# Expert products of v one slot later, behind the attention head of the slot; a diagonal for each slot

### What is the reference?

```python
def expert_block(args):
    xb, eb, gb = args
    u = jnp.take(u_tab, eb, axis=0)
    act = jax.nn.gelu(jnp.einsum('cd,ced->ce', xb, u, preferred_element_type=jnp.float32), approximate=False)
    v = jnp.take(v_tab, eb, axis=0)
    out = jnp.einsum('ce,ced->cd', (gb * act).astype(v.dtype), v, preferred_element_type=jnp.float32)
    return out.astype(xb.dtype)
```

### Which lines change?

The v products of a quad move to the next slot, while the gathers of v stay where they are, so the plan has one more slot at its end, and the outputs' last stage moves by one slot. In a slot from SLOT0 on that has at most one head and neither a tile's first nor its last, TensorE does the quad last, and VectorE and ScalarE do their part of the head last. (Slots without any head count among these too.) The diagonals are made for one quad at a time, in four buffers, instead of for two quads in two buffers of twice the size. The first normalisation of a tile is a piece of its own, so that it stays where it was among the rest.

```diff
@@ -63,12 +63,12 @@
 
 
 def layout():
-    plan = [[] for _ in range(SLOT0 + UQ + LAG + 6)]
+    plan = [[] for _ in range(SLOT0 + UQ + LAG + 7)]
 
     def put(x, *piece):
         plan[x].append(piece)
 
-    for q in range(UQ + LAG):
+    for q in range(UQ + LAG + 1):
         put(SLOT0 + q, "quad", q)
     for i in range(TILES * NH):
         x = i if i < NH else SLOT0 + (i - NH) // 2 if i < 2 * NH else SLOT0 + NH // 2 + i - 2 * NH
@@ -84,6 +84,8 @@
             put(x, "turned", t)
             put(x if t > 1 else NH, "post", t - 1)
             put(x, "first", t)
+        if hd == HA + 1:
+            put(x, "half", t)
         put(x, "att", t, hd)
         if hd == NH - 1:
             put(x, "end", t)
@@ -126,13 +128,13 @@
         put(SLOT0 + 4 * n + 4, "gelu", n)
         put(SLOT0 + 4 * n + 6, "wq", n)
         put(SLOT0 + 4 * n + LAG - 3, "turn_w", n)
-        for half in range(2):
-            put(SLOT0 + 4 * n + 2 * half + LAG - 1, "diag", n, half)
+        for j in range(4):
+            put(SLOT0 + 4 * n + j + LAG - 1, "diag", n, j)
     for t in range(TILES):
         for i in range(3):
-            put(SLOT0 + (t + 1) * TILE_Q + LAG + (2 * i if t + 1 < TILES else i), "finish", t, i)
+            put(SLOT0 + (t + 1) * TILE_Q + LAG + 1 + (2 * i if t + 1 < TILES else i), "finish", t, i)
     for i in range(3):
-        put(SLOT0 + UQ + LAG + i, "finish", SAMPLE, i)
+        put(SLOT0 + UQ + LAG + 1 + i, "finish", SAMPLE, i)
     return plan
 
 
@@ -144,7 +146,7 @@
         "hidden": 2, "query": 1, "score": 1, "sample_turn_lists": 2}
 
 
-def tensor_order(pieces):
+def tensor_order(pieces, beside):
     head, rest, uses = [], [], 0
     for p in pieces:
         if p[0] in BIG and uses + USES[p[0]] <= 2 and not any(r[0] in ("turned", "post", "merged", "hidden") for r in pieces):
@@ -152,18 +154,30 @@
             uses += USES[p[0]]
         else:
             rest.append(p)
+    if beside:
+        rest.sort(key=lambda p: 1 if p[0] == "quad" else 0)
     return head + rest
 
 
 FIRST = {"quad": 0, "gelu": 1, "turn_w": 1, "wq": 1, "diag": 1, "index": 1, "square": 1}
 
 
-def other_order(pieces):
-    return sorted(pieces, key=lambda p: FIRST.get(p[0], 2))
-
-
-PE_PLAN = [tensor_order(pieces) for pieces in PLAN]
-PLAN = [other_order(pieces) for pieces in PLAN]
+ATT = ("first", "att", "end")
+
+
+def beside(x, pieces):
+
+    names = [p[0] for p in pieces]
+    return x >= SLOT0 and names.count("att") <= 1 and "first" not in names and "end" not in names
+
+
+def other_order(pieces, beside):
+
+    return sorted(pieces, key=lambda p: 3 if beside and p[0] in ATT else FIRST.get(p[0], 2))
+
+
+PE_PLAN = [tensor_order(pieces, beside(x, pieces)) for x, pieces in enumerate(PLAN)]
+PLAN = [other_order(pieces, beside(x, pieces)) for x, pieces in enumerate(PLAN)]
 
 MISC = {}
 for _pieces in PE_PLAN:
@@ -295,7 +309,7 @@
 
         U = [XS[:, (2 + j) * D:(3 + j) * D] for j in range(3)] + [Z[:, 0, 0:D]]
         V = [WR[:, (8 + j) * D:(9 + j) * D] for j in range(8)]
-        diag = [Z[:, j, QB:QB + 8 * R].rearrange("p (s c) -> p s c", s=8) for j in range(2)]
+        diag = [Z[:, j // 2, QB + j % 2 * 4 * R:QB + (j % 2 + 1) * 4 * R].rearrange("p (s c) -> p s c", s=4) for j in range(4)]
         eVu = [Z[:, t, 2 * D:2 * D + SLOTS].bitcast(u32) for t in range(2)]
         hbc = [WR[:, j * D:(j + 1) * D] for j in range(DEC)]
         junk, yjunk = O, [Z[:, c, VA:VA + CHUNK] for c in range(2)]
@@ -612,7 +626,7 @@
                         if q < UQ:
                             for j in range(QUAD):
                                 fetch_u(q * QUAD + j)
-                        if q >= LAG:
+                        if LAG <= q < UQ + LAG:
                             for j in range(QUAD):
                                 fetch_v((q - LAG) * QUAD + j)
 
@@ -685,7 +699,7 @@
                         n = at[0]
                         act.wait_ge(S["w"], n + 1)
                         if n >= 2:
-                            act.wait_ge(S["diag"], 2 * n - 2)
+                            act.wait_ge(S["diag"], 4 * n - 4)
                         regroup(wS[:, n % 2, :], gelus[:, n % 4, :], S["wS"])
                     elif stage == "gate":
                         c, m = at[0] // ALL, Z_ORDER[at[0] % ALL]
@@ -868,7 +882,7 @@
                 last.then_inc(S["sO"], 1)
 
             def quad(q):
-                v = q - LAG
+                v = q - LAG - 1
                 if not 0 <= v < UQ:
                     return
                 t = v // TILE_Q
@@ -898,7 +912,7 @@
                         if j % G == G - 1:
                             last.then_inc(S["v_used"], 1)
                     return
-                pe.wait_ge(S["diag"], v // 2 + 1)
+                pe.wait_ge(S["diag"], v + 1)
                 for first in range(0, QUAD, G):
                     for j in range(G):
                         s = QUAD * v + first + j
@@ -906,7 +920,7 @@
                     for c in range(2):
                         for j in range(G):
                             s = QUAD * v + first + j
-                            last = nc.tensor.matmul(b[c][R * j:R * j + R, :], diag[v // 2 % 2][:, s % 8, :],
+                            last = nc.tensor.matmul(b[c][R * j:R * j + R, :], diag[v % 4][:, s % 4, :],
                                                     V[V_AT[s]][:, c * CHUNK:(c + 1) * CHUNK],
                                                     start=False, stop=s % SLOTS >= SLOTS - G, skip_group_check=True)
                     last.then_inc(S["v_used"], 1)
@@ -1302,13 +1316,13 @@
                 V_.tensor_tensor(gelus[:, n % 4, :], gelus[:, n % 4, :], gate_all[:, n // PH % 2, h * TOPK:(h + 1) * TOPK], ALU.mult)\
                     .then_inc(S["w"], 1)
 
-            def diagonals(n, half):
-                m = 2 * n + half
+            def diagonals(n, j):
+                v = 4 * n + j
                 dve.wait_ge(S["wS"], n + 1)
-                if m >= 2:
-                    dve.wait_ge(S["v_used"], 8 * (m - 1) // G)
-                V_.tensor_tensor(diag[m % 2], idG[:, :].unsqueeze(1).to_broadcast([P, 8, R]),
-                                 wS[:, n % 2, 8 * half:8 * half + 8].unsqueeze(2).to_broadcast([P, 8, R]), ALU.mult)\
+                if v >= 4:
+                    dve.wait_ge(S["v_used"], QUAD * (v - 3) // G)
+                V_.tensor_tensor(diag[v % 4], idG[:, :].unsqueeze(1).to_broadcast([P, 4, R]),
+                                 wS[:, n % 2, 4 * j:4 * j + 4].unsqueeze(2).to_broadcast([P, 4, R]), ALU.mult)\
                     .then_inc(S["diag"], 1)
 
             for pieces in PLAN:
@@ -1333,10 +1347,10 @@
                         scored(at[0], 1)
                     elif stage == "att":
                         t, hd = at
-                        if hd == HA + 1:
-                            normalise(t, 0)
                         if hd + 2 < NH:
                             scored(t, hd + 2)
+                    elif stage == "half":
+                        normalise(at[0], 0)
                     elif stage == "end":
                         normalise(at[0], 1)
                     elif stage == "sample_qk":
```

### What does the profiler show before the change?

One profiled execution on the slowest core, in us unless ns is written; L12 is line 12 of the kernel. 1 busy time (PEld: TensorE's weight loads), 2 busy tenths in 40 slices (PEclk: granted clock), 3 DMA queues, 4 the chain that ended last, 5 costly groups with the idle time before them and its releaser, 6 DMA issues.

```text
span 2165.7 us, 19151 instructions
## 1 busy us (share of the span) xinstructions
PE 1474.1 (68%) x5562; PEld 699.2 (32%) x5562; DVE 1202.4 (56%) x3269; ACT 360.8 (17%) x894; POOL 1141.1 (53%) x1081
## 2 busy tenths in 40 slices
PE   6999879956667558665676666665666566544567
PEld 4444435535434224332222222222222233221111
DVE  2015450027765655565465468777877777876430
ACT  1002332112221212211111001122111112100000
POOL 2020000003354665566556677777777777767764
PEclk9999988876688788877798888888888888877779
DMA  9989961456599896899898999999999999999997
GB/s 322 373 297 376 331 219 63 151 204 213 196 347 362 308 369 242 308 332 334 300 332 305 397 407 406 387 370 383 409 400 391 393 391 361 372 403 369 387 378 297
DMA packets 230425, 713.83 MB, mean 330 GB/s; under 512 B 21336, under 2 KB 49912, under 8 KB 230296
## 3 DMA queue, kind: packets, MB, share of 16 engines
q0 software_dynamic: 166912, 612.40, 75.4%
q1 hardware_dynamic: 63408, 100.19, 13.3%
HBM read 707.99 MB, written 72.65 MB: 360 GB/s over the span
## 4 chain that ended last, share of the span: by engine, by line
PE 28%; issue 24%; DMA 18%; POOL 16%; DVE 10%; ACT 2%; SPq 1%; POOLq 0%; DVEq 0%; ACTq 0%
POOL WR L573 10%; DMA WR<-in_peer_v_dram,arena 9%; PE bank L804 6%; PE bank L909 6%; DMA XS<-in_peer_u_dram,e_all 5%; PE bank L923 5%; POOL XS L573 3%; DVE XS L1277 3%; POOL arena L573 3%; DMA arena<-in_peer_u_dram,e_all 2%; PE bank L1009 2%; PE bank L988 2%; PE bank L1029 1%; DMA WR<-out_dram 1%; PE bank L862 1%
## 5 line engine op out<-in xcount | busy, mean ns | idle before, releaser
L909 PE MATMUL bank<-WR,arena 128*64 128x512 f32 x2048 | 639.1, 769 | 554.4 <-DMA WR<-in_peer_v_dram,arena 553.9
L573 POOL DMA_INDIRECT XS<-in_peer_u_dram,e_all x384 | 433.4, 1129 | 569.0 <-DVE e_all L1259 220.7
L573 POOL DMA_INDIRECT WR<-in_peer_v_dram,arena x512 | 538.8, 1052 | 162.0 <-issue 154.3
L1277 DVE SCALAR_TENSOR_TENSOR XS<-XS,GT 128x1024 f32<-128x1024 f32 x384 | 462.5, 1223 | 191.2 <-DMA XS<-in_peer_u_dram,e_all 185.6
L909 PEld LDWEIGHTS bank<-WR,arena 128*64 128x64 f32 x2048 | 184.8, 173 | 961.6 <-issue 782.5
L923 PE MATMUL bank<-WR,XS 128*128 128x512 f32 x320 | 159.4, 657 | 20.3 <-ACT GT L693 19.0
L1277 DVE SCALAR_TENSOR_TENSOR arena<-arena,GT 128x1024 f32<-128x1024 f32 x128 | 157.0, 1226 | 20.4 <-DMA arena<-in_peer_u_dram,e_all 18.0
L573 POOL DMA_INDIRECT arena<-in_peer_u_dram,e_all x128 | 124.0, 969 | 42.6 <-issue 36.9
L640 ACT ACTIVATE XS<-bank 128x256 f32<-128x256 f32 (+1 forms) x90 | 36.0, 403 | 645.5 <-PE bank L1037 419.1
L804 PE MATMUL bank<-WR,XS 128*128 128x512 f32 x320 | 137.6, 592 | 0.6 <-ACT arena L631 0.6
L923 PEld LDWEIGHTS bank<-WR,XS 128*128 128x128 f32 x320 | 66.4, 213 | 101.5 <-issue 100.8
(11 more groups left out here) (192 smaller groups left out, 1675.3 us busy)
## 6 DMA issues: line engine op xcount, KB each, us to landing
out_dram<-in_cache_a_k_dram POOLq DMA_DIRECT2D x8, 4064.0 KB, 51.0
out_dram<-in_cache_a_v_dram POOLq DMA_DIRECT2D x8, 4064.0 KB, 49.9
GT<-in_w_peer_q_dram SPq DMA_DIRECT2D x17, 1024.0 KB, 7.0
WR<-in_w_in_dram SPq DMA_DIRECT2D x8, 2048.0 KB, 22.6
WR<-in_w_out_dram SPq DMA_DIRECT2D x6, 2048.0 KB, 10.4
WR<-in_peer_v_dram,arena POOLq DMA_INDIRECT x512, 6.6
WR<-in_w_branch_a_dram SPq DMA_DIRECT2D x6, 1024.0 KB, 6.9
WR<-in_w_branch_b_dram SPq DMA_DIRECT2D x6, 1024.0 KB, 9.0
```

Of the source, the lines that this page charges most:

```text
L573: nc.gpsimd.indirect_dma_start(dst, None, table, bass.IndirectOffsetOnAxis(ap=idx, axis=0))\
L909: last = nc.tensor.matmul(b[c][R * j:R * j + R, :], diag[v // 2 % 2][:, s % 8, :], V[V_AT[s]][:, c * CHUNK:(c + 1) * CHUNK], start=False, ...
L1277: V_.scalar_tensor_tensor(u, u, 1.0, hidden[q // TILE_Q], ALU.mult, ALU.mult, accum_out=dots[:, s // TOPK % 4, s % TOPK:s % TOPK + 1]).the ...
```

### How fast was the old version?

| what | value |
|---|---|
| median time | 2174.11 us (2159.33 to 2185.02) |
| profiled execution, time / span | 2167.45 us / 2165.7 us |
| TensorE busy | 68% |
| VectorE busy | 56% |
| ScalarE busy | 17% |
| GpSimd busy | 53% |
| moved by DMA | 713.83 MB, mean 330 GB/s |
| VectorE diagonals (L1310) | 64, 686 ns each |

### What was predicted before the run?

The prediction took a ring of waits through TensorE, VectorE and GpSimd to bound the slots, pausing gathers. Of 53 us unused DMA time, four fifths return: 2174 - 42 = 2132 us, 2100 to 2175 in 8 cases of 10.

### What happened to the run time?

The kernel now needs 3.8% less time.

The changed kernel takes 2092.85 us (median of 10 runs, 2076.28 to 2109.47), the kernel before 2171.36 us (10 runs): a ratio of 0.962, 95% interval 0.9583 to 0.9657. That is 78.5 us less. The ratio leaves out the longest run of the changed kernel, 2109.47 us, which counts as a slow run.

The account below looks back on a forecast made before the run.

Parts of the forecast that it names:

- a ring of waits: Slots shared by head and expert products: TensorE waits for v rows 209.6 us, VectorE for score 132.7, GpSimd for u products 118.9.
- the DMA time left unused: Four stretches from 800 to 1200 us: DMA engines' idle shares add to 53 us, of which four fifths, 42 us, return.
- the discount of one fifth: Part of the 53 us not expected back, for GpSimd's in-order issue and slots with a first or last head.
- The cap: The most that can come back, from DMA idle shares between 800 and 1200 us: 53 us.
- The saturated part behind: Behind 1300 us, where DMA is full (busy 1.01 from 1300 to 1400 us): nothing can be gained.
- The change breaks the ring twice: TensorE takes v rows asked for a slot earlier, after the head's work; VectorE and ScalarE do u products and retrieval before the head.
- The way to the other side: v buffers freed just before refill, so a late TensorE stalls GpSimd 0.3 us in 130 slots: 2213 us; slower by over 1%: 0.08.

### Why was the prediction right in kind and too small?

**The main cause.** In the kernel before, TensorE waited for the newest v rows ahead of the attention head and of the projections, and VectorE needed the results of those before it went on to its next u products, behind which GpSimd asks for the next rows. So a landing was waited for on the way to asking for more: a ring of waits. It did not bind in every slot: from 640 to 1300 us, some 44 slots, VectorE waited for a head's score 22 times and GpSimd for a u product 19 times. The change moves that wait off the way, and over quads 11 to 60 (a quad is the four u and four v tiles of one slot) the same 237 MB move at 380 GB/s instead of 337, in 623 instead of 703 us, and GpSimd is idle for 200 instead of 273 us. The wait alone does it: in a kernel with the v products a slot later and the old order, putting back nothing but TensorE's wait for the newest rows ahead of the head made these quads 694.1 us instead of 619.9, VectorE's wait for the score 132.5 us as it was before (132.7), and the whole kernel 2192 us, against 2101 without the wait and 2171 for the kernel before. TensorE's own speed is no rival: with the wait and without it TensorE was busy for 467.3 and 460.9 us of these quads, at a granted clock of 0.81 and 0.87.

**That the ring bound the kernel, and that it would open, was right.** The prediction named this ring and said that the change would open it. TensorE's wait for rows, VectorE's for the score and GpSimd's for the u products fell from 209.6, 132.7 and 118.9 us (640 to 1300 us) to 105.7, 10.0 and 45.8. The Trainium skill, page "DMA: Bandwidth & Descriptors", section "Anatomy of one DMA — SWDGE (gpsimd) path", says that any wait on a semaphore happens on the issuing engine's sequencer before dispatch, and the DMA engines just consume their queues; the trace agrees: from 1000 to 1100 us, where GpSimd stood still four times, for 1.3, 6.2, 6.0 and 12.8 us, until a u product was done, the DMA engines had 0.86 of their time filled, and from 1000 to 1100 us in the changed kernel 1.01.

**The step that failed is the size of the gain: the DMA time left unused, 53 us, of which 42 were to return.** The prediction added up what the DMA engines' busy share lacked to 1 in the four stretches from 800 to 1200 us, and took four fifths of it. 79.9 us came back. Two things made the term small. First the stretch: the sum began at 800 us and ended at 1200, while v products run from 625 us on. From 617 to 810 us (quads 11 to 24) 23.1 us came back, and a further 3.1 us behind 1203 us. Second the discount of one fifth for GpSimd's in-order issue and for slots that keep the old order, for which no row gave a size: in the stretch that was counted (quads 24 to 50, 810 to 1203 us) 53.7 us came back. So 53.7 + 23.1 + 3.1 = 79.9 us, not 42.

**The cap was not a cap either.** The sum took the idle share of the DMA engines as the most that can return. Their rate says more: the four stretches moved 278, 333, 306 and 333 GB/s, 312.5 in the mean, against 396 when full, so by bytes 400 x (1 - 312.5 / 396) = 84 us were free where the busy shares gave 53. That 53.7 us came back there is therefore no proof of the 53: two thirds of a larger room were taken, and the changed kernel still moves 370 GB/s in these quads. Over quads 11 to 60, 237 MB at 387 GB/s (the rate of the kernel before from 1320 to 2060 us) would take 612 us by this estimate, so 91 us were to be had, and 80 were taken. The saturated part behind, quads 60 to the end, gave nothing, as the prediction had it: 845.9 us before, 848.0 after.

**"The change breaks the ring twice" was true and misleading.** The two breaks are the v products a slot later, and the head's work ahead of them with VectorE's and ScalarE's part of the head last. Either break is enough. The later v products with their diagonals, in the old order, took 2101.1 us (ratio 0.963). The new order, with the old lag and the old diagonals, took 2090.0 us (0.955), and TensorE's part of that order alone 2100.5 us (0.967); both halves together have 0.962. All lie within 1.2% of each other, against 3.8% for the gain, and quads 11 to 60 took 619.9, 615.5, 622.9 and 622.8 us in them, so the second half adds nothing that shows. The finer diagonals are at most a convenience: they are not in the kernel that took 2090.0 us.

**VectorE's and ScalarE's order** alone took 2151.7 us (0.988): with the head's part last, the retrieval can be done while TensorE waits, but the u products of the next slot still stand behind the score, for which VectorE waited 86.0 us instead of 132.7. It helps only where there are heads (quads 11 to 40 in 403.4 us instead of 430.7, quads 40 to 60 in 274.5 and 271.9), which fits the same ring.

**The way to the other side, v buffers freed too late, did not come about as a loss, but it is real.** The prediction put it at 39 us for the whole kernel, with 2213 us as its time. In the changed kernel GpSimd waits 38.6 us for v buffers from 640 to 1300 us. When TensorE was made to wait for the newest rows first and to do the products of the older ones last, GpSimd waited 642.3 us for buffers and the kernel took 2790.8 us. With two quads of buffers, the products a slot later and behind the head were safe here only as long as nothing ahead of them waited for the next landing.

**What stays open.** When TensorE's products were taken out of the way from landing to head and the wait was left, two slots took 26.3 us instead of 27.7, where 6.6 us less had been worked out. In that stretch GpSimd needed 25.4 us from the first gather of one slot to the first gather two slots later (1003.48 to 1028.83 us), and waited for a u product only 2.3 us of it; most of the time went to its 16 gathers, which an earlier head does not shorten. How much of the 6.6 us each wait took up is not shown. That kernel also loses 31 us behind quad 60, 25.5 of them behind the first u product of the last quad, where little but gathers and products of v is left; which wait makes them is not shown either.

### What carries over to other kernels?

On an engine that works in program order, put a wait for the newest transfer behind everything that others need in order to ask for more transfers. Here either the order or one more stage of lag did it, and both together gave no more. Look for the pattern landing, product, other engine, next request in the waits, and test it by putting the bare wait back, with the buffers still freed early. To see what such a stall is worth at most, take the bytes of the whole stretch in which it acts over the rate that the same kernel reaches when it is full (91 us here, of which 80 came), not the idle share of a few windows (53 us), and don't discount it without a row that says why.

### What did the runs show of the hardware?

In this case the busy share of the DMA engines was not in proportion to their rate. In one trace a share of 0.86 went with 311 GB/s and 1.03 with 403 (quads 24 to 50 and 50 to 60), so the rate was 0.77 of the full one where the share was 0.83 of it. (What the engines moved beside the gathers differs between the two stretches, and nothing here says why the two measures part.) With gathers of 512 KB, 8 of them asked for in a slot, all DMA together moved 403 to 405 GB/s over 114 to 117 us (quads 50 to 60, before and after) on this one core. The Trainium skill, page "DMA: Bandwidth & Descriptors", section "Specifications", lists 435 GB/s for the fabric and about 358 GB/s as the limit of HBM for one core; the trace agrees with the first as a bound and goes past the second, so with one core at work the measurement decides.
